# Eight experts sent ahead, and the small work between the engines divided anew, in a conv, attention and PEER block on eight cores

### Which function is being tuned?

```python
mod = silu(c) @ w_ada + b_ada                       # six rows: shift, scale, gate, twice
h = rms_norm(x, g_pre_mix) * (1 + sc1) + sh1
p = h @ w_in                                         # conv value and gate, q, k, v
conv = silu(layer_norm(depthwise31(a * sigmoid(gate))))
att = neighbourhood_attention(q, k, v, k_ctx, v_ctx, rpb)     # 8 heads of 64
x = x + gt1 * rms_norm(concat(conv, att) @ w_out, g_post_mix)
h = rms_norm(x, g_pre_ffn) * (1 + sc2) + sh2
for head in range(8):                                # PEER
    s1, i1 = top_k(q1 @ keys1, 16); s2, i2 = top_k(q2 @ keys2, 16)
    top_s, pos = top_k(s1[:, None] + s2[None, :], 16)         # 16 experts of 16384
    idx = (i1[:, None] * 128 + i2[None, :])[pos]
    f += sum(softmax(top_s) * gelu(h . u_emb[idx]) * v_emb[idx])
x = x + gt2 * rms_norm(f, g_post_ffn)
```

### Which lines change?

ScalarE copies all 896 columns of the turned probabilities, and the four column rows later on; there are three buffers of turned probabilities for two. VectorE adds 15 w_ada tiles and TensorE one. Three of these sums now stand within the taps, and seven instead of nine come before attention's first scores and one just after them. The loads are put in another order, and the turn of head 0 comes ahead of the last projection of v. For PEER head 0, the first key score is made before the rest of the second query, the search of the first side begins with it, and the first eight indices are made and released before the second eight are looked for.

```diff
+        MOD_AT_TAP = {18: 0, 21: 1, 24: 2}
-        EARLY = KD + 1
-        ROW_SUMS = NADA - 3
+        EARLY = KD
+        ROW_SUMS = NADA - 1
+        EIGHT = TOPK // 2
@@ sync
+            for i in range(6, 8):
+                load_tile(i)
             for m in range(ADAS):
-                for i in range(6 + 2 * m, 8 + 2 * m):
+                for i in range(8 + 2 * m, 10 + 2 * m):
                     load_tile(i)
                 load_mod(m)
...
             for k in range(0, KD, 2):
+                if k >= 4:
+                    sp.wait_ge(wout_in[k // 2 - 2], 16)
                 sp.dma_start(w_out[:, k:k + 2], ...)
@@ tensor
-                    pe.wait_ge(act_read, len(by_act))
+                    pe.wait_ge(act_read, len(by_act) - 1)
                 if u >= 1:
                     pe.wait_ge(pT_act, u)
-                    pe.wait_ge(pT_dve, u)
...
             scores(1)
+            turn_probs(0)
             project_v(CA + 2)
-            turn_probs(0)
             turn_probs(1)
...
+            def first_search():
+                pe.wait_ge(wq_in[0], 16)
+                query_terms(0, 0, range(KD)).then_inc(q_mm, 1)
+                query_terms(0, 1, range(KD // 2))
+                pe.wait_ge(keys_in, 16)
+                pe.wait_ge(gate_read, 2)
+                pe.wait_ge(cols_done, 2)
+                key_score(0, 0)
+                query_terms(0, 1, range(KD // 2, KD)).then_inc(q_mm, 1)
+                key_score(0, 1)
@@ scalar
-                if u >= 2:
-                    act.wait_ge(out_mm, u - 1)
-                nc.scalar.copy(probT[:, u % 2, 0:HALF], banks(PT_BANKS)[:, 0:HALF]).then_inc(pT_act, 1)
+                if u >= PROBS:
+                    act.wait_ge(out_mm, u - PROBS + 1)
+                nc.scalar.copy(probT[:, u % PROBS, :], banks(PT_BANKS)[:, 0:TT * P]).then_inc(pT_act, 1)
...
+            act.wait_ge(col_mm, 1)
+            nc.scalar.copy(col_rows, bank(ROW_BANK)).then_inc(col_out, 1)
@@ gpsimd
-                if n % TOPK == 0:
-                    pool.wait_ge(idx_done, n // TOPK + 1)
+                if n in (0, EIGHT):
+                    pool.wait_ge(idx_done, n // EIGHT + 1)
+                elif n % TOPK == 0:
+                    pool.wait_ge(idx_done, n // TOPK + 2)
@@ vector
                 if tap in LO_AT_TAP:
                     split_weights(LO_AT_TAP[tap])
+                if tap in MOD_AT_TAP:
+                    add_mod(MOD_AT_TAP[tap])
...
             biased_scores(0)
             biased_scores(1)
+            add_mod(7)
             normalise(0)
...
-                copy_probs(2 * g - 2)
...
+            def route_first():
...
+                for k0 in (0, EIGHT):
+                    if k0:
+                        without_top()
+                        next_top()
+                        where_top()
+                    shifts(k0, EIGHT)
+                    differences(EIGHT)
+                    ranks(EIGHT)
+                    mark(EIGHT)
+                    for s in range(2):
+                        pick(s, EIGHT)
+                    collect(EIGHT)
+                    indices(0, k0, EIGHT)
```

More of the change, by code:

```diff
@@ L185, in build @@
         g_post1 = wide.take(D)
+        g_post2 = wide.take(D)
         wq_first = wide.take(2, D)
@@ L197, in build @@
         bias = [bias_a[:, h] if h < BIAS_A else bias_b[:, h - BIAS_A] for h in range(HEADS)]
-        qkv = region("qkv_reg", CA * KEYS + TT * D_NA + CA * OWN + 3 * KEYS + 2 * TT * P)
+        PROBS = 3
+        qkv = region("qkv_reg", CA * KEYS + TT * D_NA + CA * OWN + 3 * KEYS + PROBS * TT * P)
         k_sb = qkv.take(CA, KEYS)
@@ L208, in build @@
         score = [qkv.take(KEYS) for _ in range(SCORES - 1)]
-        probT = qkv.take(2, TT * P)
+        probT = qkv.take(PROBS, TT * P)
         qkv.at = score_at
@@ L357, in build @@
         pT_act = sem("pT_act")
-        pT_dve = sem("pT_dve")
         out_mm = sem("out_mm")
@@ L524, in _ @@
             sp.dma_start(macc[0:1].rearrange("p a n -> p (a n)"), io["b_rows"]).then_inc(brow_in, 16)
+            for i in range(6, 8):
+                load_tile(i)
             for m in range(ADAS):
-                for i in range(6 + 2 * m, 8 + 2 * m):
+                for i in range(8 + 2 * m, 10 + 2 * m):
                     load_tile(i)
                 load_mod(m)
-            for i in range(14, 18):
+            for i in range(16, 18):
                 load_tile(i)
@@ L549, in load_query_weights @@
                 sp.dma_start(wq[h], io["wq_t"][h]).then_inc(wq_in[h], 16)
+            sp.wait_ge(wout_in[KD // 2 - 2], 16)
+            sp.dma_start(g_post1, io["g_rows"][0]).then_inc(grow_in, 16)
             load_query_weights(0)
+            sp.dma_start(g_post2, io["g_rows"][1]).then_inc(grow_in, 16)
             for m in range(EARLY + ADAS, NADA):
                 load_mod(m)
-                if m == NADA - 2:
+                if m == EARLY + ADAS:
                     load_query_weights(1)
@@ L658, in _ @@
                 project(number[("q", t, OWN0)], 1, i, OWN)
-                if t == 1:
+                if t == 2:
                     pe.wait_ge(conv_summed, 1)
@@ L743, in outputs @@
                         last = nc.tensor.matmul(bank(O_BANK)[HD * j:HD * j + HD, cols], v_sb[rows, b, d0:d0 + HD],
-                                                probT[rows, j, b * P:(b + 1) * P], start=(b == 0), stop=(b == TT - 1))
+                                                probT[rows, u % PROBS, b * P:(b + 1) * P], start=(b == 0), stop=(b == TT - 1))
                 last.then_inc(out_mm, 2)
@@ L750, in mix @@
                     pe.wait_ge(swished, CC)
+                    pe.wait_ge(act_read, len(by_act))
                 if k == 0 and h == 1:
@@ L804, in tokens_of_h2, with query_terms, key_score @@
                 last.then_inc(h2_ps_done, 1)
+            def query_terms(h, s, ks):
+                for k in ks:
+                    if h == 0 and s == 0 and k in h2T_by_act:
+                        pe.wait_ge(h2T_act, h2T_by_act.index(k) + 1)
+                    if h == 0 and s == 0 and k in h2T_by_dve:
+                        pe.wait_ge(h2T_dve, h2T_by_dve.index(k) + 1)
+                    last = nc.tensor.matmul(bank(Q_BANKS[s])[:, 0:P], wq[h][:, s, k * P:(k + 1) * P],
+                                            h2T[:, k, :], start=(k == 0), stop=(k == KD - 1))
+                return last
+            def key_score(h, s):
+                pe.wait_ge(q_out, 2 * h + s + 1)
+                if h >= 1:
+                    pe.wait_ge(s_out, 2 * h + s - 1)
+                nc.tensor.matmul(bank(SC_BANKS[s])[:, 0:PK], qh[:, s, :], keys_sb[:, 2 * h + s, :],
+                                 start=True, stop=True).then_inc(s_mm, 1)
+            def first_search():
[8 more added lines that the diff above has]
+                key_score(0, 1)
             def queries(h):
@@ L809, in queries @@
                 for s in range(2):
[L810 to L820, removed]
+                    pe.wait_ge(q_out, 2 * h + s - 1)
+                    query_terms(h, s, range(KD)).then_inc(q_mm, 1)
             def key_scores(h):
[L823 to L826, removed]
                 for s in range(2):
[L828 to L833, removed]
+                    key_score(h, s)
             def add_rows(b):
@@ L848, in add_rows @@
                     last.then_inc(f_mm, 1)
-            for h in range(3):
+            first_search()
+            tokens_of_h2()
+            for m in range(2, 4):
+                gate_rows(m)
+            for h in range(1, 3):
                 queries(h)
                 key_scores(h)
[L854 to L857, removed]
             for b in range(BATCHES):
@@ L961, in _ @@
                     take(i)
-                if n == number[("q", 2, OWN0)]:
+                if n == number[("v", 3, 0)]:
                     square_conv()
@@ L965, in _ @@
             conv_deviation()
+            swish_conv()
             read_piece(spread)
-            swish_conv()
             def probs(u):
@@ L993, in _ @@
                     probs(2 * g)
+                if g == 1:
+                    read_piece(spread + 2)
                 copy_probs(2 * g - 1)
@@ L1099, in gather @@
             def gather(n):
-                if n % TOPK == 0:
-                    pool.wait_ge(idx_done, n // TOPK + 1)
+                if n in (0, EIGHT):
+                    pool.wait_ge(idx_done, n // EIGHT + 1)
+                elif n % TOPK == 0:
+                    pool.wait_ge(idx_done, n // TOPK + 2)
                 if n == 0:
                     pool.wait_ge(col_mm, 1)
+                if n == 7:
+                    pool.wait_ge(gate_read, 4)
                 if n == PAIR_BUFS - 1:
@@ L1218, in _ @@
             channel_sum(conv)
-            for m in range(MODS_BEFORE_CENTRED):
-                add_mod(m)
-            split_weights(len(tiles) - 1)
+            add_mod(3)
             v.wait_ge(mean_mm, 1)
@@ L1224, in _ @@
```

(129 more changed lines are left out.)

12 lines of the change are left out of this document (removed).

### Where does the old version spend its time?

One profiled execution on the slowest core, in us unless ns is written; L12 is line 12 of the kernel. 1 busy time (PEld: TensorE's weight loads), 2 busy tenths in 40 slices (PEclk: granted clock), 3 DMA queues, 4 the chain that ended last, 5 costly groups with the idle time before them and its releaser, 6 DMA issues.

```text
span 628.2 us, 6013 instructions; the slowest of 8 cores (619.4 to 628.2 us)
## 1 busy us (share of the span) xinstructions
PE 469.3 (75%) x1892; PEld 234.5 (37%) x1892; DVE 372.1 (59%) x997; ACT 168.7 (27%) x402; POOL 124.4 (20%) x139
## 2 busy tenths in 40 slices
PE   2468899997998667677696687687766777577765
PEld 0037655554555642243252343234322222222322
DVE  0059899987864966555655555555555654444434
ACT  1168542235514121311311311221131121111113
POOL 2000000000000333232232232332323232222200
PEclk9997999999999898898897998888979788988888
DMA  8993988397999699999999999999999999999991
GB/s 226 347 312 118 299 275 251 117 318 278 310 323 336 216 297 345 331 343 343 337 334 343 336 328 347 336 340 332 335 346 340 339 341 340 330 340 340 345 339 71
DMA packets 30289, 191.94 MB, mean 306 GB/s; under 512 B 3313, under 2 KB 3569, under 8 KB 9649
## 3 DMA queue, kind: packets, MB, share of 16 engines
q0 software_dynamic: 18432, 134.23, 62.9%
q1 hardware_dynamic: 11826, 57.34, 28.2%
HBM read 191.03 MB, written 0.52 MB: 305 GB/s over the span
## 4 chain that ended last, share of the span: by engine, by line
DMA 54%; PE 18%; DVE 18%; issue 4%; ACT 3%; SPq 2%; POOL 0%; DVEq 0%; ACTq 0%
DMA ada_reg<-in_peer_uv,idx 44%; PE ps L843 10%; DMA wide_reg<-in_w_in_t 5%; DVE conv_reg L1205 5%; DMA wide_reg<-in_peer_uv,idx 4%; DVE macc L1191 2%; PE ps L758 2%; DMA ada_reg<-in_w_ada 2%; DVE wide_reg L1132 2%; DVE wide_reg L1512 1%; DVE wide_reg L1154 1%; PE ps L818 1%; PE ps L610 1%; SPq L497 1%; PE ps L743 1%
## 5 line engine op out<-in xcount | busy, mean ns | idle before, releaser
L1512 DVE CUSTOM_DVE_ANT_0 wide_reg<-wide_reg,ps 128x1024 f32<-128x1024 f32 x63 | 77.0, 1222 | 86.5 <-DMA wide_reg<-in_peer_uv,idx 86.5
L1108 POOL DMA_INDIRECT ada_reg<-in_peer_uv,idx x52 | 48.9, 940 | 310.6 <-DVE idx L1452 207.2
L1512 DVE CUSTOM_DVE_ANT_0 wide_reg<-ada_reg,ps 128x1024 f32<-128x1024 f32 x52 | 63.5, 1221 | 67.6 <-DMA ada_reg<-in_peer_uv,idx 67.4
L1057 ACT ACTIVATE conv_reg<-conv_reg 128x2 f32<-128x2 f32 (+1 forms) x65 | 13.3, 205 | 292.9 <-DVE conv_reg L1512 292.9
L843 PE MATMUL ps<-ada_reg,conv_reg 128*128 128x512 f32 x112 | 60.2, 687 | 32.3 <-ACT conv_reg L1051 30.9
L843 PE MATMUL ps<-wide_reg,conv_reg 128*128 128x512 f32 x120 | 68.4, 719 | 20.2 <-ACT conv_reg L1051 20.2
L1108 POOL DMA_INDIRECT wide_reg<-in_peer_uv,idx x63 | 59.0, 937 | 113.7 <-PE ps L843 112.3
L843 PE MATMUL ps<-wide_reg 128*128 128x512 f32 x132 | 69.7, 677 | 14.7 <-ACT wide_reg L1051 14.7
L610 PE MATMUL ps<-wide_reg 128*128 128x158 bf16 (+2 forms) x480 | 56.7, 281 | 7.1 <-DVE wide_reg L1154 4.2
L843 PE MATMUL ps<-ada_reg,wide_reg 128*128 128x512 f32 x96 | 44.2, 603 | 15.9 <-ACT wide_reg L1051 15.9
L843 PEld LDWEIGHTS ps<-wide_reg 128*128 128x128 f32 x132 | 28.5, 222 | 56.6 <-issue 34.7
(11 more groups left out here) (206 smaller groups left out, 554.9 us busy)
## 6 DMA issues: line engine op xcount, KB each, us to landing
ada_reg<-in_w_ada SPq DMA_DIRECT2D x20, 1024.0 KB, 9.2
wide_reg<-in_w_in_t SPq DMA_DIRECT2D x20, 512.0 KB, 6.7
wide_reg<-in_w_out SPq DMA_DIRECT2D x4, 1024.0 KB, 14.1
qkv_reg<-in_wq_t SPq DMA_DIRECT2D x4, 1024.0 KB, 22.0
slab_reg<-in_xs SPq DMA_DIRECT2D x6, 512.0 KB, 23.1
qkv_reg<-in_w_ada SPq DMA_DIRECT2D x3, 1024.0 KB, 22.4
slab_reg<-in_wq_t SPq DMA_DIRECT2D x3, 1024.0 KB, 13.2
slab_reg<-in_bias SPq DMA_DIRECT2D x5, 288.0 KB, 8.1
```

The source lines that it names most:

```text
L1057: nc.scalar.activation(gelu[:, cols], dots[:, cols], ACT.Gelu_apprx_tanh).then_inc(gelu_done, 1)
L1108: pool.indirect_dma_start(uv_buf[n % PAIR_BUFS], None, io["peer_uv"], bass.IndirectOffsetOnAxis(ap=idx[:, n:n + 1], axis=0)).then_inc(uv_i ...
L1512: nc.vector.tensor_tensor_reduce(prod, uv_buf[n % PAIR_BUFS][:, 0:D], banks(Y_BANKS), 1.0, 0.0, ALU.mult, ALU.add, dots[:, n:n + 1]).then_ ...
```

### What were the times without the change?

| what | before |
|---|---|
| median of three runs | 630.2 us (629.26 to 632.01) |
| the profiled execution | 630.0 us, span of the slowest core (core 5) 628.2 us |
| spans of the other cores | 619.4 to 627.7 us |
| busy: PE, DVE, ACT, POOL | 469.3, 372.1, 168.7, 124.4 us |
| DMA queue of the 128 picks | 134.23 MB, 62.9% of 16 engines' span |
| DMA queue of the other loads | 57.34 MB, 28.2% |
| first pick sent | 212.06 us |
| one w_ada tile added on VectorE (L1191) | 2349 ns |
| chain that ended last | DMA 54%, PE 18%, DVE 18%, issue 4%, ACT 3% |

### Faster or slower?

New time over old: 0.996, so close to no change.

The changed kernel takes 627.2 us against 629.45 us for the kernel before; the ratio is 0.996, with an interval of 0.9945 to 0.9975. That is about 2.5 us faster: the right way, but a third of the 7 us that were forecast, and inside the half a per cent to which the forecast gave a chance of only 0.12.

A forecast was written before the change was run, and what follows sets the result against it. Expert-row transfers were taken to bind the kernel from the first pick on. Gains ahead of it, 2.3 + 2 + 0.5 + 3.5 = 8.3 us, less 1 us for loads the picks meet, gave 623 us, range 618 to 628.

The forecast's parts named there:

- 1 us lost where picks meet other loads: At the picks of expert rows: 1 us taken off the summed gain for loads that the earlier picks then meet.
- That the transfers of expert rows bind and that the change moves the time only through the first pick: From the first pick at 212.06 us, expert-row transfers bind (DMA 0.99 busy); the change can only bring that pick forward.
- Attention gains 4.3 us (2.3 for the wait, 2 for the copies): In attention: two sums fewer remove TensorE's wait at the second scores, 2.3 us; copies leaving VectorE's path give 2 us.
- The column rows gain 0.5 us: At the column rows: ScalarE copying and two tiles fewer on TensorE save about 0.5 us.
- The search gains 3.5 us: PEER head 0's search: earlier start 0.8, second eight out 1.1, half-width ranks and marks 1, overlap 0.7; together 3.5 us.
- The limit of about 10 us of idle DMA time: Ahead of the first pick: idle DMA time, 4 us at 150-180 and 5.6 us at 200-220, caps the gain.
- The way to the other side: Three sums in the taps put the convolution 7 us later, splits and attention wait, time 633 us; slower was given 0.04.

### Why was the prediction wrong?

The forecast was 623 us (618 to 628), from 8.3 us gained ahead of the first pick less 1 us lost where picks meet other loads. The measured time of 627.2 us lies in that range, near its upper end, but of the forecast gain of 7 us a third was measured: the ratio is 0.996, about 2.5 us.

**The main cause.** The lead that attention gains is lost in a wait for the last w_ada tiles. (The mixed rows below are the product with w_out; the y step is VectorE's first step on them; the first pick is the first transfer of expert rows.) In its order of work VectorE has to sum three of them (12 to 14) before it may touch the mixed rows, and the DMA queue brings them late: the loop that sends for tiles ahead of w_out now ends one tile sooner, with index 11, as the kernel counts one sum fewer ahead of attention; the last four tiles stand behind w_out (itself now paced by waits) and three of them behind the first two query weights. Before, VectorE's last tile was 12, sent for ahead of w_out, and TensorE summed the other three behind the mixing. On the slowest core the mixed rows were ready at 182.97 us for 189.77 before, but VectorE waited 2.04, 3.20 and 0.90 us for tiles and took them up at 189.79 us for 189.84. The slowest w_ada tile took 14.2 to 18.6 us from issue to landing on the eight cores, for 10.0 to 10.8 us before. With only the two query weights' loads moved behind the tiles it took 9.5 to 12.4 us, the ratio went from 0.996 to 0.987 (0.984 to 0.990), which is 8.1 us of 629.8, and the y step came 0.25 us after the mixed rows on the mean for 5.7: the gain was there, and the order of the loads took it. That it is also about the forecast sum is in part luck, as the terms came out otherwise (below). The one tile fewer ahead of w_out and the pacing of w_out were not tried by themselves. Nor was the same reordering put on the kernel before; there no engine waited for a w_ada tile between 170 and 200 us, so such a wait was not there to be won. The Trainium skill ("DMA: Bandwidth & Descriptors", section "Queues, rings and completion order") has each DMA engine take the descriptors of a ring in the ring's order. The trace agrees: a tile sent for at 168.19 us behind 2 MB of query weights was waited for until 184.27 us.

**That the transfers of expert rows bind and that the change moves the time only through the first pick** was right: span less first pick is 413.6 us on the mean of the cores before and 412.6 us after.

**Attention gains 4.3 us (2.3 for the wait, 2 for the copies)** was too little, not too much: the mixed rows came 6.0 us sooner on the mean, 3.3 us of it up to the second scores, where the wait was gone on all eight cores, and the rest behind them. The step that failed is the next one, that this lead passes on to the first pick. The forecast gave VectorE two more sums without a term for them or for the time at which their tiles land. Of the 6.0 us, 0.4 us was left at the y step.

**The column rows gain 0.5 us** was wrong too. (TensorE makes these four rows of modulation from the sums of the w_ada tiles, and ScalarE now copies them.) On the slowest core TensorE's fewer row sums started behind VectorE's last one, and at a granted clock of 0.50 between 190 and 194 us, the lower of its two levels (1.2 and 2.4 GHz), for 1.00 before. They took 1.93 and 1.96 us, for 1.07 and 1.04 us where TensorE was kept busy ahead of them. ScalarE's copy of these rows now stands ahead of its squares, which started 4.41 us after the y step for 2.76 before. With the search part taken out of the change, the y step stood where it had been, and the first search step still came 1.6 us later (202.3 us for 200.6); the ratio was 1.002. The forecast had no term for this. With the tiles in time, from the y step to the first search step the changed kernel took 10.83 us, for 10.98 in the kernel before with only the search part of the change put on it: the column rows then gained 0.15 us of the 0.5. The Trainium skill ("TensorE: Matmul & The Clock Gate", section "Why this matters for your kernels") warns of a fall to the lower clock after idle time between matmuls; the trace agrees, with 7.09 us of idle time ahead of the row sums.

**The search gains 3.5 us** (VectorE's search of the top 16 of PEER head 0, whose first eight indices are now released ahead of the rest) was the right mechanism with too large a size. From first search step to first pick the stretch went from 9.70 to 7.85 us, 1.85 us for the 2.8 us that the forecast put on its steps (its four terms add up to 3.6 us, taken as 3.5); the earlier first key score gave the 0.8 us it was given (y step to first search step 10.98 us for 11.76 with the search part alone). This part alone, put on the kernel before, gave a ratio of 0.9957 (0.994 to 0.998): all of the measured gain.

**The limit of about 10 us of idle DMA time** was a fair bound. With the loads reordered the first pick came 8.9 us sooner than before and the engines had no idle time from 165 to 210 us; the mean span fell by 5.1 us only, as the picks then shared the engines with other loads. On the mean of the cores, then, 3.8 us were lost there and not 1 us. The kernel's time gained more than that mean, as the slowest cores gained most: over all the executions that the ratio goes by, the slowest core's span fell by 7.1 us (628.3 to 621.2) and the mean one by 5.4 us (624.0 to 618.6). The forecast did not tell these two apart.

**The way to the other side**, sums within the taps that delay attention, did not happen: on the mean of the cores ScalarE takes up the normalised convolution at 135.5 us for 145.1 before, and the mixed rows were sooner on every core.

The place of the two extra sums is not the cause. With the last three tiles back on TensorE the ratio was 0.993 (0.990 to 0.995), TensorE waited for the late tiles in VectorE's place, and on the slowest core the column rows were copied at 193.76 us for 193.72; with the loads in the better order as well it was 0.988, no better than with them alone. How much of the 0.003 that it gave by itself is the clock and how much the earlier y step stays open. What the clock costs in the time of the whole kernel was not isolated either: a run that kept TensorE busy through the wait did so for 10.88 us instead of the 6.2 meant, held back the row sums by it, and ended at 0.999.

### What carries over to other kernels?

When work moves to an earlier or to another place, ask for every operand of it when its load is sent for and what stands ahead in the same queue; a consumer that has free time is not enough. VectorE took its steps in the order in which they were written, so sums that waited for late tiles held up the step behind them that was on the path, here by 6.8 us. And where two parts of a change add up to a forecast, run each part alone: here one gave the whole gain and the other 6 us that never reached the first pick.

### What was not expected of the hardware?

Where TensorE was kept busy through its wait, 48 matmuls of 128 by 128 by 128 in float32 were written; they ran as 96 instructions in 10.88 us, 0.113 us for each instruction and 0.227 us for each that was written.

The granted clock also fell where no long wait stood. With the query weights behind the tiles it was 0.85 between 190 and 200 us on core 6, and 0.86 to 1.00 on the seven others. On core 6 it had been 1.00 up to 185 us; then TensorE stood idle for 0.70 us ahead of four small transposes and for 2.13 us behind them, and between 187 and 190 us it was 0.50. There 24 query products took 4.93 us. On core 0 the same instructions had the same idle times, 0.70 and 2.11 us, the clock stayed at 1.00, and the 24 products took 3.23 us. The stretches, core 6, core 6 and core 0:

```profile
187.00:190.00 3.00, 3.00 (x14) 2.78 (x15) 1.26 (x5) 1.50 (x4) 0.00 (x0) 0.50 1.03 336
190.00:200.00 10.00, 9.64 (x62) 8.50 (x62) 5.75 (x35) 2.02 (x4) 0.00 (x0) 0.85 0.99 342
```

```profile
187.00:190.00 3.00, 1.08 (x8) 0.85 (x8) 1.40 (x7) 1.45 (x6) 0.00 (x0) 1.00 0.99 350
```

What makes the difference between the two cores is not shown.

In the changed kernel the stretch from 190 to 200 us was granted 0.50 to 0.83 on the eight cores; in the kernel before it was 1.00 on seven of them.
